# Weight-factor sums of a seven-product feed-forward: added in place by DMAs from GpSimd instead of by GpSimd itself, and the products in another order

## The chip, the cores and the metric

The kernel runs on one core of a Trainium2 chip. The metric is the device time of one execution in microseconds. The engines are TensorE (PE), VectorE (DVE), ScalarE (ACT), GpSimd (POOL) and SyncE (SP); DMAs are issued from SP's queue and, after the change, from POOL's too.

## The reference

A stack of two transformer-like blocks in float32 over 512 tokens of width 1024. What the change touches is the gated feed-forward of the second block, which runs four times (`ffa` and `ffb` in each of two layers, called a0, b0, a1 and b1 here):

```python
def swiglu_2(x, w_gate_up, w_down):      # w_gate_up: 1024 x 5632, w_down: 2816 x 1024
    g, u = jnp.split(x @ w_gate_up, 2, axis=-1)
    return (jax.nn.silu(g) * u) @ w_down

h = h + 0.5 * swiglu_2(rms_norm(h, ffa_norm[i]), ffa_w_gate_up[i], ffa_w_down[i])
```

## The kernel before

A float32 matrix product is made of three matmuls in a faster format: each weight tile is split into a high part "hi" (ScalarE copies it into `whi`, line 427) and a low part "lo" (VectorE subtracts, into `wlo`, line 433), and TensorE adds hi·xh, hi·xl and lo·xh. Weights come by DMA as chunks of 256 columns into three raw buffers of 1 MB (`raws`); SyncE loads them in one written-out order, each when the chunk three before it no longer needs its buffer ("raw free": lo of the last piece; for chunks with sums also "sums", GpSimd's last addition).

Each feed-forward has 11 column chunks of g and u. One or two plain chunks come first (two in a0, one in b0, a1 and b1). All others are *pairs* (g and u of one chunk) that run as seven products instead of eight, in the manner of Strassen and Winograd: the chunk's weights form a two by two grid of quarters (two halves of the 128-column tiles by even and odd row tiles), and the tokens' two halves another. `PRODUCTS` lists the seven: the PSUM bank (X, Y or Z) that a product adds to, and its moving operand, a quarter of X or one of four sums TT. Each product takes one *piece* of g and one of u, a quarter or a sum of quarters of the weight; three pieces are quarters as they are, four are sums. `s_ffn_pool` makes the four sums on GpSimd, from the raw buffer into the small buffers `stmp` (line 2828). A product is 24 matmuls of 256 columns (lines 2496 to 2498). Pieces live in eight quarter-size slots of `whi` and `wlo`, so the hi of a product's pieces can start when the product four before it is done: while product i runs, ScalarE and VectorE split the pieces of product i + 3, in the last four products those of the next pair.

All engines follow an order written out by hand. ScalarE's is `s_pair_act`: it keeps three partial results (copies from PSUM into `E`, line 2557, "kept"), splits, and finishes the previous pair (`s_tail_act`: keep of the seventh product, silu at 2565, high half of the result SD at 2570). VectorE's is `s_pair_dve`: it adds banks into `E` (line 2690: C11, C22, C12), splits, and does its share of the tail. C22 matters most: the seventh product adds to bank X, and line 2486 makes TensorE wait until C22 has read that bank. A feed-forward is cut into four parts (`S_PARTS`) of 3, 3, 3 and 2 chunks. After each part comes the product with `w_down` (SD as the moving operand), which uses the same raw buffers and slots. So there are 39 pairs: parts of three pairs (two in each of the four feed-forwards), of two (the last part everywhere, the first in b0, a1 and b1), and one of a single pair (the first of a0).

## Time and profile before

| | |
|---|---|
| time, median of three runs | 4265.34 us (4258.79 to 4270.14) |
| profiled execution: time, span | 4258.39 us, 4256.6 us |
| PE busy, matmuls | 3933.7 us (92% of the span), 22330 |
| VectorE, ScalarE, GpSimd busy | 2673.6 us (63%), 1571.0 us (37%), 1015.8 us (24%) |
| DMA engines, mean busy share of SP's queue | 25.4% |
| granted TensorE clock, mean | 0.953 |

TensorE's share is high everywhere, so the table does not say where time could go; the waits do. The four stages of the feed-forward lie at 1900 to 2320 us, 2550 to 2980, 3040 to 3470 and 3760 to 4190; in each of them TensorE is busy for 360 to 377 of some 420 to 430 us. A granted clock of 1.00 is 2.4 GHz, 0.50 is 1.2 GHz.

### The profile page before, as it was taken

What the parts mean: (1) busy time and instruction counts of PE and PEld (TensorE: products, weight loads), DVE (VectorE), ACT (ScalarE), POOL (GpSimd) and SP (SyncE); (2) the same over time, 40 slices, a digit from 0 to 9 for tenths busy, and PEclk for the clock granted to TensorE, in tenths of its full rate; (3) what the DMA queues carried; (4) which work ended last, traced back from release to release, by engine and by line L of the source; (5) the groups of instructions that cost most, each with busy time, mean ns of one, the idle gap of its engine ahead of it and who ended that gap; (6) DMA issues with size and microseconds to landing.
All of it is one profiled execution on the core that took longest, in us unless ns stands there. A gap on an engine that the chain in (4) does not pass through costs nothing.

```text
span 4256.6 us, 56108 instructions
## 1 busy us (share of the span) xinstructions
PE 3933.7 (92%) x22330; PEld 3362.5 (79%) x22330; DVE 2673.6 (63%) x3882; ACT 1571.0 (37%) x2617; POOL 1015.8 (24%) x838
## 2 busy tenths in 40 slices
PE   8999999999999899998888998888898899988898
PEld 5788998888788788877887677887788878678886
DVE  6545656565489853356766647667777664676665
ACT  3235443322333232233334453334433342443333
POOL 0035540000022200031332342333233300033321
PEclk9999999999999999999999999999999999999998
DMA  6210005453311142322223112222222232012221
GB/s 207 93 47 1 2 6 183 142 165 113 116 41 64 33 137 89 96 93 70 80 90 97 60 40 84 80 80 94 67 77 90 85 95 81 11 57 95 89 87 65
DMA packets 342911, 351.28 MB, mean 83 GB/s; under 512 B 9595, under 2 KB 338107, under 8 KB 342396
## 3 DMA queue, kind: packets, MB, share of 16 engines
q1 hardware_dynamic: 342652, 347.70, 25.4%
q8 instruction: 179, 2.93, 0.3%
q14 instruction: 80, 0.66, 0.0%
HBM read 345.31 MB, written 2.10 MB: 82 GB/s over the span
## 4 chain that ended last, share of the span: by engine, by line
PE 58%; DVE 18%; ACT 5%; issue 4%; DMA 2%; POOL 0%; DVEq 0%; ACTq 0%
PE ps L449 12%; PE ps L451 12%; PE ps L450 12%; DVE wlo L433 5%; PE ps L2496 4%; PE ps L2497 4%; PE ps L2498 4%; ACT whi L427 3%; PE ps L1646 1%; DMA raw<-in_ffb_w_gate_up 1%; DMA raw<-in_ffa_w_gate_up 1%; PE ps L4041 1%; DVE SDl L2712 1%; DVE E L2690 1%; PE ps L4028 1%
## 5 line engine op out<-in xcount | busy, mean ns | idle before, releaser
L433 DVE TENSOR_TENSOR wlo<-raw,whi 128x512 fp32r<-128x512 f32 (+4 forms) x461 | 679.9, 1494 | 634.3 <-ACT whi L427 633.6
L427 ACT ACTIVATE whi<-raw 128x512 fp32r<-128x512 f32 (+4 forms) x461 | 501.7, 1109 | 1015.6 <-PE ps L451 691.3
L449 PE MATMUL ps<-X,whi 128*128 128x512 f32 x1384 | 554.2, 400 | 18.3 <-DVE wlo L433 11.8
L450 PE MATMUL ps<-X,whi 128*128 128x512 f32 x1384 | 544.9, 394 | 0.0
L451 PE MATMUL ps<-X,wlo 128*128 128x512 f32 x1384 | 544.7, 394 | 0.0
L2496 PE MATMUL ps<-TT,whi 128*128 128x256 f32 x1248 | 387.7, 311 | 158.1 <-DVE E L2690 128.3
L2828 POOL TENSOR_TENSOR stmp<-raw 128x512 f32<-128x512 f32 x156 | 245.9, 1586 | 848.3 <-DMA raw<-in_ffb_w_gate_up 344.0
L2496 PEld LDWEIGHTS ps<-TT,whi 128*128 128x128 f32 x1248 | 267.5, 214 | 168.3 <-DVE E L2690 134.4
L2497 PE MATMUL ps<-TT,whi 128*128 128x256 f32 x1248 | 380.1, 305 | 0.0
L2498 PE MATMUL ps<-TT,wlo 128*128 128x256 f32 x1248 | 379.5, 304 | 0.0
L433 DVE TENSOR_TENSOR wlo<-stmp,whi 128x512 fp32r<-128x512 f32 x312 | 286.4, 961 | 98.5 <-ACT whi L427 98.5
L449 PE MATMUL ps<-SDh,whi 128*128 128x512 f32 x704 | 287.7, 409 | 50.6 <-DVE wlo L433 26.5
L449 PEld LDWEIGHTS ps<-X,whi 128*128 128x128 f32 x1384 | 263.6, 190 | 83.0 <-issue 28.0
L450 PEld LDWEIGHTS ps<-X,whi 128*128 128x128 f32 x1384 | 263.7, 191 | 55.5 <-issue 1.7
L451 PEld LDWEIGHTS ps<-X,wlo 128*128 128x128 f32 x1384 | 263.2, 190 | 56.2
L764 POOL TENSOR_TENSOR sq<-sq,sq 128x512 f32<-128x512 f32 x56 | 80.4, 1435 | 947.1 <-ACT sq L746 947.1
L450 PE MATMUL ps<-SDl,whi 128*128 128x512 f32 x704 | 281.6, 400 | 0.0
L451 PE MATMUL ps<-SDh,wlo 128*128 128x512 f32 x704 | 280.6, 399 | 0.0
L2497 PEld LDWEIGHTS ps<-TT,whi 128*128 128x128 f32 x1248 | 268.1, 215 | 0.0
L2498 PEld LDWEIGHTS ps<-TT,wlo 128*128 128x128 f32 x1248 | 267.3, 214 | 0.0
L2496 PE MATMUL ps<-X,whi 128*128 128x256 f32 x936 | 266.8, 285 | 0.0
L2497 PE MATMUL ps<-X,whi 128*128 128x256 f32 x936 | 266.1, 284 | 0.0
(628 smaller groups left out, 8841.2 us busy)
## 6 DMA issues: line engine op xcount, KB each, us to landing
raw<-in_ffn_w SPq DMA_DIRECT2D x44, 1024.0 KB, 5.4
raw<-in_ffa_w_gate_up SPq DMA_DIRECT2D x44, 1024.0 KB, 5.2
raw<-in_ffb_w_gate_up SPq DMA_DIRECT2D x44, 1024.0 KB, 5.2
mslot<-in_mod_w SPq DMA_DIRECT2D x28, 1024.0 KB, 8.0
raw<-in_mod_w SPq DMA_DIRECT2D x20, 1024.0 KB, 6.1
raw<-in_ffa_w_down SPq DMA_DIRECT2D x24, 768.0 KB, 5.9
raw<-in_ffb_w_down SPq DMA_DIRECT2D x24, 768.0 KB, 6.0
raw<-in_ab_w_in SPq DMA_DIRECT2D x14, 1024.0 KB, 5.3
```

The costliest lines, as they stand in the source:

```text
L427: act.activation(k.target(k.whi, u), k.source(u), ACT.Copy).then_inc(*k.ev.put("act_whi", ("hi", n)))
L433: dve.tensor_tensor(k.target(k.wlo, u), k.source(u), k.target(k.whi, u).bitcast(F32), ALU.subtract).then_inc(*k.ev.put("dve_wlo", ("lo", n ...
L449: pe.matmul(o, wh, xh, start=first, stop=False)
L450: pe.matmul(o, wh, xl, start=False, stop=False)
L451: return pe.matmul(o, wl, xh, start=False, stop=last)
L764: pool.tensor_tensor(acc, k.sq[0][:, :] if m == 1 else acc, k.sq[m % 2][:, :], ALU.add).then_inc(*k.ev.put("pool_sq", ("sqsum", tag, m)))
L1646: ins = pe.matmul(ps[:, hh * 128:hh * 128 + 128], w(hh), x(hh), start=True, stop=True)
L2496: pe.matmul(o, wh[:, kk, :], xx[:, 0, :], start=first, stop=False, skip_group_check=True)
L2497: pe.matmul(o, wh[:, kk, :], xx[:, 1, :], start=False, stop=False, skip_group_check=True)
L2498: ins = pe.matmul(o, wl[:, kk, :], xx[:, 0, :], start=False, stop=last, skip_group_check=True)
L2690: dve.tensor_tensor(e, k.bk.of((st, bank, c))[:, :].rearrange("p (w t) -> p w t", w=2), e, ALU.add).then_inc(*ev.put("dve_ffn", (name, st, ...
L2828: pool.tensor_tensor(k.made(p), a, b, ALU.add if i == 1 else ALU.subtract).then_inc(*ev.put("pool_sum", ("sum", p.n), *([("sums", c2.j)] i ...
```

## The change

The four sums of a pair's weight are no longer made by GpSimd's instructions. GpSimd issues DMAs that add a source to a destination in place (`accum_op=ALU.add`): each takes 128 partitions x 4 x 128 float32 values (256 KB, in rows of 512 bytes) and adds them onto a quarter of the raw buffer. The second piece is quarter (1,0) with (1,1) added; the fifth is (0,0) with (1,0) added, the latter read again from HBM since the buffer's (1,0) is gone (`columns`); the fourth adds (0,0) from HBM to the second; the sixth adds (0,1) to the fourth. A piece that is overwritten has to be split first, so the sums wait for lo: the fifth for lo of the first piece, the fourth for lo of the second, the sixth for lo of the fourth. The `stmp` buffers go, and with them SyncE's wait for "sums".

Since a DMA can add but not subtract, the pieces' signs differ from before; the signs move into TT (a scale of -1 in ScalarE's copy and VectorE's low half) and into the two factors of the gate, each of which changes from tensor_tensor to scalar_tensor_tensor with a constant 1 or -1.

The products change places: ("Y", (1, 0)) is third and ("X", 1) fourth; the third now takes a plain quarter and the fourth a sum. On VectorE the three additions into `E` stand ahead of the splits of their step instead of behind them, and C11 comes a step earlier.

```diff
-        if u.piece in DIRECT:
-            return self.quarter(u.c, *DIRECT[u.piece])
-        return self.made(u)
-
-    def made(self, u):
-        return self.stmp[2 * (u.piece in (2, 5)) + u.w][:, :, :]
+        return self.quarter(u.c, *PLACE[u.piece])
...
+def columns(k, c, m, half):
+
+    src = k.I[c.src[0]]
+    for x in c.src[1]:
+        src = src[x]
+    return src[c.r0:c.r0 + c.nk * 128, c.c0 + m * 128:c.c0 + m * 128 + 128].rearrange(
+        "(k two p) c -> p two k c", two=2, p=128)[:, half, :, :]
...
         sp.wait_ge(*k.ev.at(("raw free", j - NR)))
-        if k.W.list[j - NR].pieces:
-            sp.wait_ge(*k.ev.at(("sums", j - NR)))
...
-DIRECT = {0: (0, 0), 3: (0, 1), 6: (1, 1)}
+PLACE = ((0, 0), (1, 0), (0, 1), (1, 0), (0, 0), (1, 0), (1, 1))
+SUMS = (1, 3, 4, 5)
...
-PRODUCTS = (("X", (0, 0)), ("Z", 0), ("X", 1), ("Y", (1, 0)), ("X", 2), ("Z", (1, 1)), ("X", 3))
+PRODUCTS = (("X", (0, 0)), ("Z", 0), ("Y", (1, 0)), ("X", 1), ("X", 2), ("Z", (1, 1)), ("X", 3))
...
-        if i in (1, 2, 3):
+        if i in (1, 2, 4):
             act.wait_ge(*ev.at(("mm", st, i - 1, c)))
...
     for i in range(7):
+        if i == 3:
+            s_add_dve(k, dve, st, c, "C11", "Y", 2, 3, e[:, 0, :, 0:256])
+        if i == 5:
+            s_add_dve(k, dve, st, c, "C22", "X", 4, 5, e[:, 1, :, 256:512])
+        if i == 6:
+            s_add_dve(k, dve, st, c, "C12", "Z", 5, 4, e[:, 0, :, 256:512])
         if i > 0:
             for n in s_freed(k, st, c, i - 1):
                 split_lo(k, dve, n)
         if tail and i < 3:
             s_tail_dve(k, dve, st, c - 1, i)
-        if i == 4:
-            s_add_dve(k, dve, st, c, "C11", "Y", 3, 2, e[:, 0, :, 0:256])
-        if i == 5:
-            s_add_dve(k, dve, st, c, "C22", "X", 4, 5, e[:, 1, :, 256:512])
         if i == 6:
-            s_add_dve(k, dve, st, c, "C12", "Z", 5, 4, e[:, 0, :, 256:512])
...
+def s_add_pool(k, pool, u, src):
+
+    pool.dma_start(k.quarter(u.c, *PLACE[u.piece]), src, accum_op=ALU.add).then_inc(
+        *k.ev.put(f"d_sum{u.piece}{u.w}", ("sum", u.n), n=16))
...
+        pair = [k.W[(st, what, c)] for what in "gu"]
+        for c2 in pair:
+            pool.wait_ge(*ev.at(("raw", c2.j)))
+            s_add_pool(k, pool, c2.pieces[1], k.quarter(c2, 1, 1))
+        for c2 in pair:
+            pool.wait_ge(*ev.at(("lo", c2.pieces[0].n)))
+            s_add_pool(k, pool, c2.pieces[4], columns(k, c2, 1, 0))
+        for c2 in pair:
+            pool.wait_ge(*ev.at(("lo", c2.pieces[1].n)))
+            s_add_pool(k, pool, c2.pieces[3], columns(k, c2, 0, 0))
+        for c2 in pair:
+            pool.wait_ge(*ev.at(("lo", c2.pieces[3].n)))
+            s_add_pool(k, pool, c2.pieces[5], k.quarter(c2, 0, 1))
```

VectorE, before the change, from the lo of the last piece of the first pair (chunk 3 of a0; its raw buffers are raw1 and raw2) into the next pair (raw0 and raw1); the E rows are C11, C22 and C12:

```order
L433 TENSOR_TENSOR wlo1_61<-raw1_56,whi1_59 128x512
L433 TENSOR_TENSOR wlo1_61<-raw2_57,whi1_59 128x512
L433 TENSOR_TENSOR wlo1_61<-raw0_55,whi1_59 128x512
L433 TENSOR_TENSOR wlo1_61<-raw1_56,whi1_59 128x512
L2690 TENSOR_TENSOR E_1_158<-ps0,E_1_158 128x2x256
L433 TENSOR_TENSOR wlo0_60<-stmp_161,whi0_58 128x512
L433 TENSOR_TENSOR wlo0_60<-stmp_1_162,whi0_58 128x512
L2690 TENSOR_TENSOR E_1_158<-ps5,E_1_158 128x2x256
L433 TENSOR_TENSOR wlo0_60<-stmp_2_163,whi0_58 128x512
L433 TENSOR_TENSOR wlo0_60<-stmp_3_164,whi0_58 128x512
L2690 TENSOR_TENSOR E_1_158<-ps6,E_1_158 128x2x256
```

VectorE, after the change, the same place:

```order
L2693 TENSOR_TENSOR E_1_158<-ps0,E_1_158 128x2x256
L436 TENSOR_TENSOR wlo1_61<-raw1_56,whi1_59 128x512
L436 TENSOR_TENSOR wlo1_61<-raw2_57,whi1_59 128x512
L436 TENSOR_TENSOR wlo1_61<-raw0_55,whi1_59 128x512
L436 TENSOR_TENSOR wlo1_61<-raw1_56,whi1_59 128x512
L2693 TENSOR_TENSOR E_1_158<-ps5,E_1_158 128x2x256
L436 TENSOR_TENSOR wlo0_60<-raw0_55,whi0_58 128x512
L436 TENSOR_TENSOR wlo0_60<-raw1_56,whi0_58 128x512
L2693 TENSOR_TENSOR E_1_158<-ps6,E_1_158 128x2x256
L436 TENSOR_TENSOR wlo0_60<-raw0_55,whi0_58 128x512
L436 TENSOR_TENSOR wlo0_60<-raw1_56,whi0_58 128x512
```

C11 has moved ahead of the last piece's two lo, and C22 ahead of the two lo of the next pair's second piece.

GpSimd, before the change, all that it does for one pair (chunk 4 of a0, g in raw0 and u in raw1), with the semaphores that each waits for (dve_wlo is VectorE's lo, d_raw the load):

```order
L2828 TENSOR_TENSOR stmp_161<-raw0_55 128x512 [waits dve_wlo,d_raw0]
L2828 TENSOR_TENSOR stmp_1_162<-raw1_56 128x512 [waits dve_wlo,d_raw1]
L2828 TENSOR_TENSOR stmp_2_163<-stmp_161,raw0_55 128x512 [waits pool_sum,dve_wlo]
L2828 TENSOR_TENSOR stmp_3_164<-stmp_1_162,raw1_56 128x512 [waits pool_sum,dve_wlo]
L2828 TENSOR_TENSOR stmp_161<-raw0_55 128x512 [waits pool_sum,dve_wlo]
L2828 TENSOR_TENSOR stmp_1_162<-raw1_56 128x512 [waits pool_sum,dve_wlo]
L2828 TENSOR_TENSOR stmp_2_163<-raw0_55,stmp_2_163 128x512 [waits pool_sum,dve_wlo]
L2828 TENSOR_TENSOR stmp_3_164<-raw1_56,stmp_3_164 128x512 [waits pool_sum,dve_wlo]
```

GpSimd, after the change, the same pair:

```order
L2815 DMA raw0_55<-raw0_55 128x4x128 [waits d_raw0]
L2815 DMA raw1_56<-raw1_56 128x4x128 [waits d_raw1]
L2815 DMA raw0_55<-in_ffa_w_gate_up_2 128x4x128 [waits dve_wlo]
L2815 DMA raw1_56<-in_ffa_w_gate_up_2 128x4x128 [waits dve_wlo]
L2815 DMA raw0_55<-in_ffa_w_gate_up_2 128x4x128 [waits dve_wlo]
L2815 DMA raw1_56<-in_ffa_w_gate_up_2 128x4x128 [waits dve_wlo]
L2815 DMA raw0_55<-raw0_55 128x4x128 [waits dve_wlo]
L2815 DMA raw1_56<-raw1_56 128x4x128 [waits dve_wlo]
```

Eight additions have become eight DMA issues with the same count of waits for lo; the second half of the sums no longer waits for GpSimd's own earlier ones but for the lo of a summed piece.

## Rows read from the trace of the kernel before

**Rows 1.** PE's table of waits: line waited for, us in total, times, longest
```profile
PE ps L2496 <- DVE E L2690: 128.3, 30, 7.1
...
PE ps L2496 <- ACT E L2557: 17.3, 5, 4.9
```
**Rows 2.** Timeline of PE: start, duration, instruction, [idle before it <- releaser]
```profile
2127.73 0.28 PE L2496 MATMUL ps<-X,whi 128*128 128x256 f32 x1
...
2130.61 0.28 PE L2496 MATMUL ps<-TT,whi 128*128 128x256 f32 x1
...
2141.03 0.58 PE L2496 MATMUL ps<-TT,whi 128*128 128x256 f32 x1 [4.50 <-DVE E L2690]
...
2170.58 0.58 PE L2496 MATMUL ps<-TT,whi 128*128 128x256 f32 x1 [6.74 <-DVE E L2690]
...
2193.39 0.28 PE L2496 MATMUL ps<-TT,whi 128*128 128x256 f32 x1
...
2587.17 0.58 PE L2496 MATMUL ps<-TT,whi 128*128 128x256 f32 x1 [4.93 <-ACT E L2557]
...
2631.44 0.39 PE L2496 MATMUL ps<-TT,whi 128*128 128x256 f32 x1 [1.16 <-DVE E L2690]
```
**Rows 3.** Stretches: engines' busy time; last three: granted clock, DMA share, GB/s
```profile
2128.00:2136.50 8.50, 8.50 (x72) 8.32 (x70) 3.41 (x6) 3.24 (x6) 1.31 (x2) 1.00 0.69 222
...
2141.00:2146.00 5.00, 4.97 (x24) 4.98 (x25) 4.90 (x5) 0.63 (x1) 5.00 (x4) 0.53 0.00 0
```
**Rows 4.** Timeline of VectorE, the same part of a0
```profile
2113.67 1.28 DVE L433 TENSOR_TENSOR wlo<-stmp,whi 128x512 fp32r<-128x512 f32 x2
...
2120.63 1.28 DVE L433 TENSOR_TENSOR wlo<-stmp,whi 128x512 fp32r<-128x512 f32 x2
...
2129.07 1.90 DVE L433 TENSOR_TENSOR wlo<-raw,whi 128x512 fp32r<-128x512 f32 x3 [0.26 <-ACT whi L427]
...
2135.81 1.22 DVE L433 TENSOR_TENSOR wlo<-raw,whi 128x512 fp32r<-128x512 f32 x1 [4.84 <-ACT whi L427]
...
2137.55 2.82 DVE L433 TENSOR_TENSOR wlo<-stmp,whi 128x512 fp32r<-128x512 f32 x2
...
2140.29 0.68 DVE L2690 TENSOR_TENSOR E<-ps,E 128x512 f32<-128x512 f32 x1
...
2152.71 1.79 DVE L2712 TENSOR_TENSOR SDl<-E,SDh 128x512 fp32r<-128x512 f32 x1
```
**Rows 5.** Timeline of ScalarE, the same part
```profile
2120.41 1.14 ACT L427 ACTIVATE whi<-raw 128x512 fp32r<-128x512 f32 x2
...
2135.14 0.63 ACT L427 ACTIVATE whi<-raw 128x512 fp32r<-128x512 f32 x1 [5.06 <-DMA raw<-in_ffa_w_gate_up]
...
2146.85 0.58 ACT L2557 ACTIVATE E<-ps 128x512 f32<-128x512 f32 x1
...
2164.72 0.63 ACT L427 ACTIVATE whi<-raw 128x512 fp32r<-128x512 f32 x1 [5.39 <-DMA raw<-in_ffa_w_gate_up]
```
**Rows 6.** Timeline of SyncE's DMA issues
```profile
2129.79 0.99 SPq L411 DMA_DIRECT2D raw<-in_ffa_w_gate_up  x2
```
**Rows 7.** Groups of GpSimd by line: count, busy us, mean ns
```profile
L2828 POOL TENSOR_TENSOR stmp<-raw 128x512 f32<-128x512 f32 x156 | 245.9, 1586 | 848.3 <-DMA raw<-in_ffb_w_gate_up 344.0 <-DMA raw<-in_ffa_w_gate_up 343.9 <-DVE wlo L433 160.5
```
**Rows 8.** DMA issues: form, count, KB each, median us to landing
```profile
raw<-in_ffa_w_gate_up SPq DMA_DIRECT2D x44, 1024.0 KB, 5.2
...
raw<-in_uqx SPq DMA_DIRECT2D x4, 256.0 KB, 2.7
```
**Rows 9.** Timeline of VectorE at the start of stage b0
```profile
2581.95 3.42 DVE L433 TENSOR_TENSOR wlo<-raw,whi 128x512 fp32r<-128x512 f32 x2
...
2585.29 0.67 DVE L2779 TENSOR_TENSOR E<-E,ps 128x512 f32<-128x512 f32 x1
...
2593.84 1.90 DVE L433 TENSOR_TENSOR wlo<-raw,whi 128x512 fp32r<-128x512 f32 x3 [2.59 <-ACT whi L427]
```
**Rows 10.** Line 810 by duration: ns min/median/max
```profile
L810 DVE SCALAR_TENSOR_TENSOR h<-dtmp,h x128: 691/693/1785, 1984.8 to 4187.0; 128x512 f32<-128x512 f32 x128
```

More of the change, by code:

```diff
@@ L411, in load_chunk @@
     sp.dma_start(k.raw3(c), src).then_inc(*k.ev.put(f"d_raw{j % NR}", ("raw", j), n=16))
-DIRECT = {0: (0, 0), 3: (0, 1), 6: (1, 1)}
+PLACE = ((0, 0), (1, 0), (0, 1), (1, 0), (0, 0), (1, 0), (1, 1))
+SUMS = (1, 3, 4, 5)
 def split_hi(k, act, n):
     u = k.W.split[n]
-    if u.piece is None or u.piece in DIRECT:
+    if u.piece not in SUMS:
         act.wait_ge(*k.ev.at(("raw", u.c.j)))
@@ L2461, in s_ffn_mem @@
     k.ttmp = [k.sb("ttmp", [128, 4, 256], R0 + (96 + 4 * i) * K) for i in range(2)]
-    k.stmp = [k.sb("stmp", [128, 4, 128], R0 + (104 + 2 * i) * K) for i in range(4)]
     k.dtmp = k.sb("dtmp", [128, L], R0 + 112 * K)
-PRODUCTS = (("X", (0, 0)), ("Z", 0), ("X", 1), ("Y", (1, 0)), ("X", 2), ("Z", (1, 1)), ("X", 3))
+PRODUCTS = (("X", (0, 0)), ("Z", 0), ("Y", (1, 0)), ("X", 1), ("X", 2), ("Z", (1, 1)), ("X", 3))
 def moving(k, x, kk):
@@ L2481, in s_pair_pe @@
     for i, (bank, x) in enumerate(PRODUCTS):
[L2482 to L2483 removed]
+        ps = room(k, pe, (st, bank, c)) if i < 3 else k.bk.of((st, bank, c))
+        if i in (3, 4, 5):
             pe.wait_ge(*ev.at(("kept", st, c, i)))
@@ L2494, in s_pair_pe @@
                 xx = moving(k, x, kk)
-                first, last = i in (0, 1, 3) and w == 0 and kk == 0, kk == 3
+                first, last = i < 3 and w == 0 and kk == 0, kk == 3
                 pe.matmul(o, wh[:, kk, :], xx[:, 0, :], start=first, stop=False, skip_group_check=True)
@@ L2609, in t_act @@
     act.wait_ge(*k.ev.at(("T sums", st, kk)))
-    act.activation(k.TT[:, :, kk, 0, :], k.ttmp[kk % 2][:, :, :], ACT.Copy).then_inc(*k.ev.put("act_x", ("T hi", st, kk)))
+    act.activation(k.TT[:, :, kk, 0, :], k.ttmp[kk % 2][:, :, :], ACT.Copy, scale=-1.0).then_inc(*k.ev.put("act_x", ("T hi", st, kk)))
 def s_ffn_act(k, act, st, norm, tag):
@@ L2680, in t_low_dve @@
     dve.wait_ge(*k.ev.at(("T hi", st, kk)))
-    dve.tensor_tensor(k.TT[:, :, kk, 1, :], k.ttmp[kk % 2][:, :, :], k.TT[:, :, kk, 0, :].bitcast(F32), ALU.subtract).then_inc(
+    dve.scalar_tensor_tensor(k.TT[:, :, kk, 1, :], k.ttmp[kk % 2][:, :, :], -1.0, k.TT[:, :, kk, 0, :].bitcast(F32), ALU.mult,
+                             ALU.subtract).then_inc(
         *k.ev.put("dve_x", ("T", st, kk)))
@@ L2698, in s_scaled_dve @@
         dve.wait_ge(*k.ev.at(x))
-    dve.tensor_tensor(e, e, k.rstd[:, :], ALU.mult).then_inc(*k.ev.put("dve_ffn", ("gr", st, part, 2 * (c - c0) + m)))
+    dve.scalar_tensor_tensor(e, e, (1.0, -1.0)[m], k.rstd[:, :], ALU.mult, ALU.mult).then_inc(
+        *k.ev.put("dve_ffn", ("gr", st, part, 2 * (c - c0) + m)))
 def s_glu_dve(k, dve, st, c, m):
@@ L2705, in s_glu_dve @@
     dve.wait_ge(*k.ev.at(("silu", st, part, 2 * (c - c0) + m)))
-    dve.tensor_tensor(e[:, m, 0, :], e[:, m, 0, :], e[:, m, 1, :], ALU.mult).then_inc(
+    dve.scalar_tensor_tensor(e[:, m, 0, :], e[:, m, 1, :], (1.0, -1.0)[m], e[:, m, 0, :], ALU.mult, ALU.mult).then_inc(
         *k.ev.put("dve_ffn", ("glu", st, part, 2 * (c - c0) + m)))
@@ L2811, in s_ffn_pool @@
     for c in range(S_FFNS[st], 11):
-        g, u = (k.W[(st, what, c)] for what in "gu")
-        for i in (1, 2, 4, 5):
-            for c2 in (g, u):
-                p = c2.pieces[i]
-                if i == 1:
-                    pool.wait_ge(*ev.at(("raw", c2.j)))
-                if i in (1, 2) and c > S_FFNS[st]:
-                    pool.wait_ge(*ev.at(("lo", k.W[(st, "gu"[p.w], c - 1)].pieces[i + 3].n)))
-                if i in (4, 5):
-                    pool.wait_ge(*ev.at(("lo", c2.pieces[i - 3].n)))
-                if i > 1:
-                    pool.wait_ge(*ev.at(("sum", c2.pieces[1 if i == 2 else 2].n)))
-                a, b = {1: (k.quarter(c2, 1, 0), k.quarter(c2, 1, 1)),
-                        2: (k.made(c2.pieces[1]), k.quarter(c2, 0, 0)),
-                        4: (k.quarter(c2, 1, 0), k.quarter(c2, 0, 0)),
-                        5: (k.quarter(c2, 0, 1), k.made(c2.pieces[2]))}[i]
-                pool.tensor_tensor(k.made(p), a, b, ALU.add if i == 1 else ALU.subtract).then_inc(
-                    *ev.put("pool_sum", ("sum", p.n), *([("sums", c2.j)] if i == 5 else [])))
+        pair = [k.W[(st, what, c)] for what in "gu"]
[11 more added lines that the diff above has]
+            s_add_pool(k, pool, c2.pieces[5], k.quarter(c2, 0, 1))
 def hy_mem(k):
```

6 lines of the change are left out of this document (2 added, 4 removed).

## The prediction

> **What bounds the kernel now.** The page comes first: of its five engines TensorE is by far the busiest, so only TensorE's waits can be won back. The table of waits names them: TensorE waits 128.3 us in 30 waits for line 2690, VectorE's additions into E, all of it inside the pair stages, and 17.3 us in five waits for ScalarE's copies into E [rows 1]. The timeline of one part of three pairs shows the pattern [rows 2]. A product of 24 matmuls takes 2.88 us (2127.73 to 2130.61), seven make a pair. Before the seventh product of the first pair TensorE stands still for 4.50 us, in the second pair for 6.74 us, in the third not at all. Going through all pairs, 23 of these waits are over 4 us: two in each of the eight parts of three pairs, one in each of the seven parts of two. A wait costs more than itself: in the 5 us behind it the granted clock is 0.53, the lower level, and the product takes 5.0 us instead of 2.9, while it is 1.00 in a stretch without waits [rows 3]. After a wait of 1.16 us the first matmul takes 0.39 us and not the 0.58 us of those behind a long wait [rows 2].
>
> What is TensorE waiting for? C22, the second L2690 of a pair, frees the X bank for the last product. VectorE's and ScalarE's rows show that it is not late by itself [rows 4, 5]. The weight "u" of the next pair lands at T = 2135.1 (ScalarE's hi starts at 2135.14), then follow lo of its first piece (2135.81), C11, two lo of the second piece (2137.55), whose hi wait on ScalarE for GpSimd's sum, and only then C22 (2140.29) and TensorE (2141.03): T + 5.9. The load itself was issued at 2129.79 [rows 6], when lo of the last piece had freed its buffer, and took 5.3 us.
>
> **What the change does, part by part.**
> *C22 goes ahead of the second piece's lo on VectorE, C11 ahead of the last piece's.* After T remain hi 0.67, lo 0.69, C22 0.68 and 0.06 to TensorE: T + 2.1 in place of T + 5.9. The sixth product ends at 2136.5, so the wait shrinks from 4.5 to 0.7 us, too short to cost the clock. C11 now stands ahead of the lo that frees the raw buffer: 0.7 us later there.
>
> *GpSimd's 312 additions go* (8 per pair; 1.6 to 1.8 us each, this form 1.6 [rows 7]). While they run, VectorE's lo takes 1.41 us (2.82 for two) against 0.64 (1.28 for two, at 2113.67) without, and the SDl subtraction at 2152.71 takes 1.79 [rows 4]. Away from the chain this is worth nothing, TensorE hides it. On the chain it gives 1.1 us back at SDl, which pays for C11.
>
> *The sums are DMAs.* Call D the time from the lo that a sum waits for to its landing. The trace has no such DMA. From below: a plain load of 256 KB takes 2.7 us. From above: a sum reads 512 rows of 512 bytes twice, as many reads as the 1024 rows of a 1 MB load, 5.2 us [rows 8], and if making its descriptors held GpSimd as long as an addition, 1.7 more with the waits around it: 6.9. Neither end is nearer in kind; I take the middle, 4.8. The sum of the second piece of "u" runs beside the next load, which was issued just behind (two issues [rows 6]): a line through the two DMA rows leaves 1.9 us at zero bytes, so 2.9 of the 4.8 is transfer, and sharing can add 0 to 2.9; I take 1.3.
>
> The Trainium skill ("DMA: Bandwidth & Descriptors", on the anatomy of one DMA from GpSimd) gives 2.0 us plus bytes over 436 GB/s, which is 2.6 us for 256 KB, an estimate from that page and close to the lower row; by it the sum below would come to some 4130 us. No run here shows it yet, and it is for a copy, not an addition.
>
> *The chain that the sums make.* They are no longer 1.6 us steps behind each other, they are D long, and each waits for the lo before it: second piece lands, sum (D + 1.3), hi and lo, sum of the fourth piece (D), hi. ScalarE does that hi before it keeps the last product of the old pair, so this keep cannot start before T + s + 2.2, with s = 2D + 1.3 = 10.9 and 2.2 for two hi, a lo and the steps between. From the keep (2146.85 now) to the landing of the following "u" (2164.72) the rows show 17.9 us [rows 5], all of it ScalarE and VectorE taking turns over silu, SD and three pieces; with 1.1 less and 0.7 more, 17.4. So TensorE gets to the second pair's last product at T + s + 2.2 + 17.4 + 2.1 = T + 32.6, now T + 35.5. It would be there at T + 22.3 (T + 2.1 and seven products), so it idles more than now, some 4 us before the sixth product and 6 before the seventh; but it ends sooner. From there to the end of the third pair it needs 25.7 us now (2170.58 to 2196.3), but the sum chain wants s + 16.0 = 26.9 (again s + 2.2, then 10.1 to lo of the sixth piece, two products 5.8, less 2.1). The part's third pair ends at T + 59.5 against T + 61.2: 1.7 gained.
>
> T itself moves. In the first pair of a part lo of the second piece is done at 2114.95, the fourth sum lands at 2119.8, before its hi (2120.41), its lo is done at 2123.2 without GpSimd beside it, the sixth piece's sum lands at 2128.0, and hi, lo, C11 and the freeing lo end at 2130.7 [rows 4, 5]. Now that lo ends at 2129.75: T is 1.0 later (nothing when D is under 3.8). A part of three gains 0.7. In a part of two the second pair is the last: TensorE reaches its sixth product at T + 19.4, lo of that piece is done at T + s + 2.2 + 10.1 = T + 23.2, and a wait of 3.8 us costs the clock 2.1 more. T + 2.1 + 26.9 + 2.1 = T + 31.1 against T + 5.9 + 25.7 = T + 31.6 gains 0.5, less 1.0. (In parts of three this wait is 1.7 in the last pair and costs no clock.)
>
> *X with the second moving operand moves from third to fourth place.* It needs ScalarE's keep of product one. In the first pair of stages b0, a1 and b1 TensorE waits 4.93, 4.71 and 4.71 us for it, in a0 2.65. In b0 it resumes at 2587.17 [rows 2], because VectorE's addition at 2585.29, which that keep comes behind, stood behind two lo of 3.42 us beside GpSimd [rows 9]. Without GpSimd they take 1.3, everything behind them is 2 us ahead, and the product put in front fills 2582.2 to 2585.1: no wait, no slow clock. The lo that frees the buffer is then bound by the sixth piece's sum: 2583.3 + 4.8 + four steps of 0.7 = 2590.8, 3.7 ahead of 2594.5 (the first of the three at 2593.84 [rows 9]). These three parts gain 0.5 + 3.7 = 4.2 each; a0's single first pair some 4.
>
> *Signs* (scalar_tensor_tensor for tensor_tensor, a scale in ScalarE's copy): the new form takes the 0.69 us of the old [rows 10], nothing.
>
> The sum: 8 × 0.7 - 4 × 0.5 + 3 × 4.2 + 4 = 20 us off. The profiled execution took 4258.4 us (span 4256.6), which gives 4238. The median of three runs lies 7 us higher; I say 4240.
>
> **Rivals.** The sum turns on D: one more microsecond costs 5 in a part of three (2 and 2 through s, 1 through T) and 3 in a part of two, 61 us together.
> 1. *Short sums.* At D = 2.7 without sharing s = 6.7 with 1.3: resume at T + 28.4, the third pair bound by TensorE; 7.1 × 8 + 6.5 × 4 + 12.1 × 3 + 5 = 124 off: 4134. For it: the 2.7 us row, and DMA engines that idle while the chain runs (share 0.00 in the second stretch of [rows 3]). Against: each byte is read twice and GpSimd has to make the descriptors.
> 2. *No change that can be told* (0.3%, 13 us, is what the runs can tell): D of 4.9 to 5.3, the break-even being 4.8 + 20/61 = 5.1.
> 3. *Slower by the chain of sums.* Place: hi of the fourth and sixth piece on ScalarE, with the keep, silu and SD copies queued behind, and the following load behind those. From D = 5.1 on it loses; at 6.9, 2.1 × 61 = 128 and the slow clock now in the eight parts of three too, 17, less the 20: 125 us, 4383. For it: the read count above. Against: the fixed part of a DMA is not paid twice. The Trainium skill ("Collectives: The Full Stack", on the bandwidth ceiling) says that a DMA addition reads two sources through one ring and so moves at half a copy's rate; no row here shows it.
> 4. *GpSimd held by its DMAs.* If a DMA held it until the sum lands, eight of 4.8 make 38 us a pair, against 29.6 now (2141.03 to 2170.58): 9 us in each of 39 pairs, near 4600. For it: eight issues a pair stand behind each other on one queue. Against: SyncE issues two loads in 1.0 us [rows 6].
>
> **Chances.** The forecast (D from 4 to 4.9): 0.30. Short sums: 0.18. No change: 0.15. Slower by the chain up to 6.9: 0.25. Beyond that, GpSimd included: 0.12. So faster 0.48, same 0.15, slower 0.37. The range runs from the short sums to the chain at D = 6.9, 4135 to 4383; the forecast's own is 4185 to 4250.
>
> **What would show it.** The DMA table gives D directly (256 KB, GpSimd, 312 issues). Right: TensorE's wait before the first pair's last product is about 1 us with the clock at 1.00 behind it; in second pairs there are two waits, some 4 us for lo of the sixth piece and 6 for C22; ScalarE's hi waits are named after DMAs of raw; VectorE's lo takes 0.69 throughout; the waits for ScalarE's E are gone. Wrong: an issue-to-landing time outside 4 to 4.9, GpSimd's queue rather than the lo before it holding a sum back, loads that take much longer than 5.3 us beside the sums, or TensorE waiting for lo of the second or fourth piece.

## The result, and the profile after

The changed kernel takes 4307.18 us, median of 5 runs (4288.73 to 4311.69), against 4265.34 for the kernel before beside it (4258.29 to 4270.14): a ratio of 1.0088, 95% interval 1.0060 to 1.0117. It is slower by 0.9%, where 0.6% faster was forecast. The profiled execution has a span of 4306.5 us. In its rows line numbers are two or three higher: L430 is hi, L436 lo, L2498 the first of the three matmul lines of a pair, L2559 ScalarE's copies of X and Z into E ("keep"), L2693 VectorE's additions into E, L2815 the DMA sums. Products, pieces and pairs are counted from the first.

From the page: busy time by engine, the queue of GpSimd's DMAs (q0, which the kernel before doesn't have), and DMAs with KB and median us from issue to landing:

```profile
PE 3959.3 (92%) x22330; PEld 3380.5 (78%) x22330; DVE 2469.5 (57%) x3882; ACT 1567.3 (36%) x2617; POOL 906.4 (21%) x838
...
q0 software_dynamic: 164736, 81.81, 16.3%
...
raw<-in_ffa_w_gate_up SPq DMA_DIRECT2D x44, 1024.0 KB, 5.3
...
raw<-raw POOLq DMA_DIRECT2D x156, 256.0 KB, 4.5
...
raw<-in_ffb_w_gate_up POOLq DMA_DIRECT2D x80, 256.0 KB, 6.7
raw<-in_ffa_w_gate_up POOLq DMA_DIRECT2D x76, 256.0 KB, 6.7
```

GpSimd and VectorE are less busy, as they should be: nothing of that helps. A sum within the loaded weight (second and sixth piece) lands 4.5 us after its issue, one whose source is read from HBM (fourth and fifth piece) after 6.7; these are medians over all places in a row of issues, and most of the difference comes from the place, as the run with another order of issues shows below. The loads are as long as before.

TensorE's table of waits (us in total, times, longest):

```profile
PE ps L2498 <- ACT E L2559: 154.1, 65, 5.0
PE ps L452 <- DVE wlo L436: 40.0, 25, 6.2
PE ps L2498 <- DVE E L2693: 29.6, 18, 3.0
```

Against [rows 1] the waits for VectorE's additions fell from 128.3 to 29.6 us, but waits for ScalarE's copies rose from 17.3 us in 5 to 154.1 in 65. The part that [rows 2] showed has them in its second and third pairs; the first rows of products behind a wait, from TensorE's timeline:

```profile
2139.84 0.39 PE L2498 MATMUL ps<-TT,whi 128*128 128x256 f32 x1 [1.68 <-ACT E L2559]
...
2147.51 0.39 PE L2498 MATMUL ps<-TT,whi 128*128 128x256 f32 x1 [1.65 <-DVE E L2693]
...
2162.16 0.39 PE L2498 MATMUL ps<-TT,whi 128*128 128x256 f32 x1 [2.87 <-ACT E L2559]
...
2168.91 0.39 PE L2498 MATMUL ps<-TT,whi 128*128 128x256 f32 x1 [2.40 <-ACT E L2559]
...
2177.26 0.39 PE L2498 MATMUL ps<-TT,whi 128*128 128x256 f32 x1 [0.85 <-DVE E L2693]
...
2191.81 0.58 PE L2498 MATMUL ps<-TT,whi 128*128 128x256 f32 x1 [2.78 <-ACT E L2559]
...
2198.57 0.39 PE L2498 MATMUL ps<-TT,whi 128*128 128x256 f32 x1 [1.27 <-ACT E L2559]
```

The part starts at 2126.50, so these are, in order: fifth and seventh product of the first pair, fourth, fifth and seventh of the second, fourth and fifth of the third. The sixth product, for which a wait had been forecast, has none. ScalarE's timeline says what stands in front of those copies:

```profile
2145.50 1.15 ACT L430 ACTIVATE whi<-raw 128x512 fp32r<-128x512 f32 x2 [5.19 <-DMA raw<-in_ffa_w_gate_up]
...
2155.95 0.63 ACT L430 ACTIVATE whi<-raw 128x512 fp32r<-128x512 f32 x1 [3.72 <-DMA raw<-in_ffa_w_gate_up]
2157.48 0.63 ACT L430 ACTIVATE whi<-raw 128x512 fp32r<-128x512 f32 x1 [0.89 <-DMA raw<-in_ffa_w_gate_up]
2158.01 0.58 ACT L2559 ACTIVATE E<-ps 128x512 f32<-128x512 f32 x1
...
2161.53 0.58 ACT L2559 ACTIVATE E<-ps 128x512 f32<-128x512 f32 x1
...
2166.20 2.17 ACT L430 ACTIVATE whi<-raw 128x512 fp32r<-128x512 f32 x4
2168.28 0.58 ACT L2559 ACTIVATE E<-ps 128x512 f32<-128x512 f32 x1
...
2175.25 1.15 ACT L430 ACTIVATE whi<-raw 128x512 fp32r<-128x512 f32 x2 [5.87 <-DMA raw<-in_ffa_w_gate_up]
```

T, the start of hi of the next "u", is 2145.50. ScalarE then stands still for the fourth piece's sum until 2157.48. Behind that hi come the copy of the old pair's last product (2158.01), silu and SD, the copy of X after the first product (2161.53), for which the fourth product waits (2162.16), four hi of the sixth and seventh piece, and behind these the copy of X after the fourth product (2168.28), for which the fifth waits (2168.91). The last row is the T of the third pair. VectorE's timeline has lo of the second piece of "u" and, at 2166.85, the two lo of the sixth piece:

```profile
2151.22 0.69 DVE L436 TENSOR_TENSOR wlo<-raw,whi 128x512 fp32r<-128x512 f32 x1 [3.17 <-ACT whi L430]
...
2166.85 1.29 DVE L436 TENSOR_TENSOR wlo<-raw,whi 128x512 fp32r<-128x512 f32 x2 [1.70 <-ACT whi L430]
```

The windows view around the third pair's fourth product (columns as in [rows 3]):

```profile
2178.00:2181.00 3.00, 3.00 (x27) 3.00 (x27) 0.39 (x1) 1.05 (x2) 2.73 (x3) 1.00 1.10 125
...
2193.00:2197.00 4.00, 4.00 (x21) 4.00 (x19) 2.30 (x5) 2.16 (x5) 0.00 (x0) 0.50 0.03 3
```

In the first row, behind a wait of 0.85 us, the granted clock is 1.00. After the fourth product's wait of 2.78 us it is 0.50, the 1.2 GHz level; the product takes 5.5 us (2191.81 to 2197.30, which is 2198.57 less the 1.27 of the next wait) in place of 2.9.

**All parts together.** From TensorE's timelines I took, for each of the 16 parts, the time from its first matmul to the start of the seventh product in the first pair (R1) and in the second (R2), and to its end. Means in us over the eight parts of three, the four last parts of two, the three first parts of b0, a1 and b1, and the single pair of a0; "forecast" is what the prediction's steps give (R1 = 16.0 + 1.0 + 2.1, R2 = 17.0 + 32.6, end = 17.0 + 59.5; 17.0 + 31.1; before less 4.2; before less 4):

```
                          three: R1    R2   end | last two: R1   end | first two: end | single: end
before                         22.0  51.5  76.8 |         21.9  47.4 |           62.7 |        24.9
forecast                       19.1  49.6  76.5 |         19.1  48.1 |           58.5 |        20.9
after                          21.0  51.2  82.8 |         20.8  52.5 |           58.6 |        21.5
a old order, GpSimd adds       18.7  48.0  76.7 |         18.8  48.4 |           60.9 |        24.9
d new order, GpSimd adds       18.8  48.8  79.0 |         18.8  49.9 |           59.6 |        21.5
c old order, DMA sums          21.0  51.8  84.3 |         20.8  53.0 |           57.8 |        21.3
e fourth sum first             20.7  49.9  80.4 |         20.7  50.7 |           57.4 |        21.5
h last copy first              21.5  49.3  78.9 |         20.7  49.5 |           55.1 |        21.5
k fourth copy earlier          22.8  53.2  81.4 |         22.6  50.5 |           54.1 |        21.5
p e and k                      22.9  51.8  78.8 |         22.7  49.5 |           52.6 |        21.5
g copies for additions         18.2  45.5  73.4 |         18.4  46.1 |           51.0 |        21.5
f no sums                      18.2  41.3  65.6 |         18.2  42.2 |           47.9 |        21.5
```

After less forecast is 8 × 6.3 + 4 × 4.4 + 3 × 0.1 + 0.6 = 69 us; the spans differ by 4306.5 - 4236.6 = 70. So the miss lies wholly in the parts of three and the last parts of two.

### The profile page after: what moved, and what is told of

Read it like the earlier page. It is cut to its first block, busy times and chain, and to the rows that moved or that the text cites. A ratio compares the mean times of both kernels' runs of the same rounds, so it can differ in the third digit from the quotient of the medians.

```text
span 4306.5 us, 55734 instructions
## 1 busy us (share of the span) xinstructions
PE 3959.3 (92%) x22330; PEld 3380.5 (78%) x22330; DVE 2469.5 (57%) x3882; ACT 1567.3 (36%) x2617; POOL 906.4 (21%) x838
## 3 DMA queue, kind: packets, MB, share of 16 engines
q0 software_dynamic: 164736, 81.81, 16.3%
## 4 chain that ended last, share of the span: by engine, by line
PE 48%; DVE 16%; DMA 12%; ACT 8%; issue 4%; POOL 1%; ACTq 0%; DVEq 0%
PE ps L452 11%; PE ps L454 11%; PE ps L453 11%; DVE wlo L436 4%; DMA raw<-raw 4%; DMA raw<-in_ffb_w_gate_up 4%; DMA raw<-in_ffa_w_gate_up 4%; ACT whi L430 4%; PE ps L2498 2%; PE ps L1649 2%; PE ps L2499 2%; PE ps L2500 2%; ACT E L2559 1%; PE ps L4048 1%; POOL raw L2815 1%
## 5 line engine op out<-in xcount | busy, mean ns | idle before, releaser
L436 DVE TENSOR_TENSOR wlo<-raw,whi 128x512 fp32r<-128x512 f32 (+4 forms) x773 | 801.3, 1060 | 902.6 <-ACT whi L430 902.4
L430 ACT ACTIVATE whi<-raw 128x512 fp32r<-128x512 f32 (+4 forms) x773 | 677.3, 911 | 1281.1 <-PE ps L454 766.3
L2498 PE MATMUL ps<-TT,whi 128*128 128x256 f32 x1248 | 395.9, 317 | 185.8 <-ACT E L2559 154.1
L2498 PEld LDWEIGHTS ps<-TT,whi 128*128 128x128 f32 x1248 | 271.4, 217 | 204.5 <-ACT E L2559 167.9
L2815 POOL DMA_DIRECT2D raw<-raw x156 | 201.2, 1399 | 947.1 <-DMA raw<-in_ffa_w_gate_up 364.3
L2499 PE MATMUL ps<-TT,whi 128*128 128x256 f32 x1248 | 385.6, 309 | 0.0
L2499 PEld LDWEIGHTS ps<-TT,whi 128*128 128x128 f32 x1248 | 272.9, 219 | 0.0
L2498 PE MATMUL ps<-X,whi 128*128 128x256 f32 x936 | 267.0, 285 | 1.9 <-DVE wlo L436 1.9
L2500 PE MATMUL ps<-X,wlo 128*128 128x256 f32 x936 | 265.4, 284 | 0.0
```

The lines of the kernel that those rows point to most:

```text
L430: act.activation(k.target(k.whi, u), k.source(u), ACT.Copy).then_inc(*k.ev.put("act_whi", ("hi", n)))
L436: dve.tensor_tensor(k.target(k.wlo, u), k.source(u), k.target(k.whi, u).bitcast(F32), ALU.subtract).then_inc(*k.ev.put("dve_wlo", ("lo", n ...
L2498: pe.matmul(o, wh[:, kk, :], xx[:, 0, :], start=first, stop=False, skip_group_check=True)
L2499: pe.matmul(o, wh[:, kk, :], xx[:, 1, :], start=False, stop=False, skip_group_check=True)
L2500: ins = pe.matmul(o, wl[:, kk, :], xx[:, 0, :], start=False, stop=last, skip_group_check=True)
L2815: pool.dma_start(k.quarter(u.c, *PLACE[u.piece]), src, accum_op=ALU.add).then_inc(*k.ev.put(f"d_sum{u.piece}{u.w}", ("sum", u.n), n=16))
```

## The experiments

Each is the changed kernel with one edit, unless it says otherwise. Ratios are to the kernel before on the same chip, with 95% intervals; differences between kernels are taken from these ratios, times 4265 us. The changed kernel's own interval is 12 us to either side, and every "off" against it below shares that.

**Is it the order of the products, or the sums?** Three kernels complete a square with the changed one: old or new order, sums by DMA or by GpSimd, the additions into `E` early in all. The old order with DMA sums (with the pieces' places and the copies that go with it):

```
-PRODUCTS = (("X", (0, 0)), ("Z", 0), ("Y", (1, 0)), ("X", 1), ("X", 2), ...
+PRODUCTS = (("X", (0, 0)), ("Z", 0), ("X", 1), ("Y", (1, 0)), ("X", 2), ...
```

> The changed kernel with the products in their old order (X, Z, X with the second operand, Y), so that the fourth sum is again that of the third piece's place; sums are still adding DMAs, VectorE's additions still stand early. Theory of the order (two products behind each other on the X bank, each waiting for a ScalarE copy of that bank): the 154 us of waits for ScalarE's copies fall to under 60 and the time goes under that of the changed kernel by 60 us or more, about 4230. Theory of the sum chain (the latency of the DMA sums sets the pair's period, and the order only sets where TensorE stands): waits move to VectorE's additions, the time stays within 20 us of 4307.

Measured: 4319.98, ratio 1.0125 (1.0096 to 1.0154).

```profile
PE ps L2498 <- ACT E L2559: 175.9, 40, 7.8
```

The theory of the order falls: the waits for copies grow, since now the third product needs the copy that stands behind the hi of a DMA sum. The other theory's time came (16 us above the changed kernel, within the noise), but not its waits: those for VectorE's additions are 42.1 us. And the new order with GpSimd's additions (the sums into buffers of their own, for which the loads wait, as before):

> The changed kernel (new order of products, early additions) with the sums made by GpSimd's own additions, as before the change. Theory of the order: the waits for ScalarE's copies at the two X products stay, over 100 us of them, and the time is near the 4307 of the changed kernel or within 30 us. Theory of the sum chain: steps of 1.6 us instead of about 5 bring each pair forward by some 6 us, the waits for ScalarE's copies fall under 60 us, and the time is at 4200 or below, in spite of VectorE's longer lo beside GpSimd.

Measured: 4269.06, ratio 1.0008 (0.9995 to 1.0021). Neither theory's time came: 34 us under the changed kernel, not over 100. The 127.3 us of waits for copies are those of the theory of the order. With the kernel before and only VectorE's additions moved forward:

```
     for i in range(7):
+        if i == 4:
+            s_add_dve(k, dve, st, c, "C11", ...)    # C22 at 5, C12 at 6 likewise
         if i > 0:
             for n in s_freed(k, st, c, i - 1):
                 split_lo(k, dve, n)
```

> The kernel before with one edit: VectorE's additions C11, C22 and C12 stand ahead of the lo steps of the same turn. GpSimd still adds, the products keep their order. If early additions are worth what the prediction says (TensorE gets its last product at T + 2.1 and not T + 5.9), the wait of 4.5 us at each first pair shrinks to about 1, the keep behind it starts some 6 us earlier and the following load too: 6 us in each of 15 parts, about 90 us off, some 4175 us. If instead the lo steps that now stand later hold back the loads by as much (each lo is 1.4 us beside GpSimd), the time stays within 13 us of 4265.

Measured: 4252.06, ratio 0.9969 (0.9956 to 0.9982): 13 us off, the second case. Its waits for VectorE's additions fall to 44.5 us, those for ScalarE's copies rise to 103.7 in 27: the wait moved there without any DMA.

```profile
PE ps L2496 <- ACT E L2557: 103.7, 27, 4.9
PE ps L2496 <- DVE E L2690: 44.5, 23, 3.5
```

So early additions alone are worth 13 us, and DMA sums cost 34 us in the new order (changed kernel against d) and 67 in the old (c against a). The new order by itself costs 17 us with GpSimd's additions (d against a); the 16 us that it gains with DMA sums (changed kernel against c) are within the noise. In the table, a has R1 3.3 us sooner than the kernel before, but the stretch from R2 to the end takes 28.7 us in place of 25.3, and the parts of three end where they did; in d it takes 30.2. So the end of a part grows without any DMA sum, too.

**What in the sums costs?** First the bounds: no sums, and sums that only copy.

```
-    if u.piece not in SUMS:          # f: every piece waits for its load alone,
+    if True:                         #    and s_ffn_pool issues nothing
-        src, accum_op=ALU.add)       # g
+        src)
```

> The changed kernel without any of the sums: every piece is split straight from a quarter of the loaded weight, so the factor sums are left out of the computation; order, additions and copies stay. If the DMA sums hold the changed kernel back, nearly all of the 154 us of waits for ScalarE's copies goes and the parts of three fall from 82 us to below 72, the kernel to 4150 or less. If the order of the products or the early additions cost by themselves, over half of these waits stay and the time is above 4250.

> The changed kernel with plain copying DMAs in place of the adding ones, with the same rows, sources, issues and waits; what is left out is the addition, a sum's place holds one term only. If reading the destination and adding is what makes a sum some 4.5 us long, issue to landing falls to 2.7 to 3.5 us and the time by 40 us or more, to 4265 or less. If the length comes from GpSimd's issue and the 512-byte rows, the DMA table shows 4 us or more and the time stays within 20 us of 4307.

Measured: f 4094.49 (0.9600, 0.9586 to 0.9614), waits for copies 28.3 us; g 4183.61 (0.9802, 0.9774 to 0.9830), waits for copies 87.8. g's page has, for queue, GpSimd's line (busy us and mean ns) and landing:

```profile
q0 software_dynamic: 24960, 81.81, 6.6%
...
L2815 POOL DMA_DIRECT2D raw<-raw x156 | 116.9, 752 | 959.6 <-DMA raw<-in_ffa_w_gate_up 371.3
...
raw<-raw POOLq DMA_DIRECT2D x156, 256.0 KB, 3.0
...
raw<-in_ffb_w_gate_up POOLq DMA_DIRECT2D x80, 256.0 KB, 4.1
```

The same bytes copied land 1.5 us (within the buffer) and 2.6 us (from HBM) sooner than added, and the kernel is 122 us faster, GpSimd's shorter issues (0.75 us) included: 58 us for each of the 2.1 us between the means (5.6 and 3.5), beside the 61 that the prediction gave for a microsecond of D. f is 208 us under the changed kernel; 86 of that are still lost with copies.

**Which sum is late first?** GpSimd's timeline of the first pair shows four issues in a row, the two of the fifth piece ahead of the fourth's; the row above them, of VectorE's, has the four lo of the first and second piece, which release them:

```profile
2119.87 2.49 DVE L436 TENSOR_TENSOR wlo<-raw,whi 128x512 fp32r<-128x512 f32 x4
```

```profile
2120.85 5.22 POOL L2815 DMA_DIRECT2D raw<-in_ffa_w_gate_up  x4 [7.51 <-DVE wlo L436]
```

```profile
2131.04 0.63 ACT L430 ACTIVATE whi<-raw 128x512 fp32r<-128x512 f32 x1 [0.79 <-DMA raw<-in_ffa_w_gate_up]
```

An issue holds GpSimd 1.3 us. From the end of those lo (2122.36) to hi of the fourth piece of "u" are 8.7 us. So the pairs of issues were exchanged:

```
         for c2 in pair:
-            pool.wait_ge(*ev.at(("lo", c2.pieces[0].n)))
-            s_add_pool(k, pool, c2.pieces[4], columns(k, c2, 1, 0))
+            pool.wait_ge(*ev.at(("lo", c2.pieces[1].n)))
+            s_add_pool(k, pool, c2.pieces[3], columns(k, c2, 0, 0))
```

> The changed kernel with one edit on GpSimd's queue: the two DMA sums of the fourth piece are issued ahead of the two of the fifth. Theory of the queue (the fourth piece's sum is late because four issues of 1.3 us stand in a row and the fifth piece's are ahead): the hi of the fourth piece comes about 2.6 us earlier in every pair, the landing of the next load with it, 2 to 3 us in each of 39 pairs, some 80 us off, 4225. Theory of the order alone: the product before it still waits for ScalarE's copies and the time moves by less than 20 us. If the fifth piece's sum becomes the late one, it gets slower.

Measured: 4275.19, ratio 1.0025 (1.0011 to 1.0039), 27 us off, a third of what the theory of the queue expected and more than the other did.

```profile
raw<-raw POOLq DMA_DIRECT2D x156, 256.0 KB, 5.5
...
raw<-in_ffb_w_gate_up POOLq DMA_DIRECT2D x80, 256.0 KB, 5.9
```

The HBM sums now land after 5.9 us, those within the buffer after 5.5 (4.5 before): the place in a row of issues counts more than the source. Sorted by place (a row being issues that start while the one before still holds GpSimd), the changed kernel's sums within the buffer land 4.4 us after their issue as the first of a row and 5.9 as the second, those from HBM after 5.3, 6.0, 7.0 and 7.6 from first to fourth. In e those that come first take 4.6 us from HBM and 4.5 within the buffer.

In the table e gives 0.3 us at R1 and about 1 in each stretch behind it. In the first pairs of parts of three the fourth piece's second sum lands 2.0 us sooner (2.3 us after the part's start, 4.3 before), but the fifth piece's 4.4 later (5.5 for 1.1), and the sixth piece's, behind whose split the buffer comes free, only 0.5 sooner (10.4 for 10.9). There the row of four is late as a whole, whichever sum stands first; with copies, shorter in issue and in transfer, R1 is 2.8 us earlier.

**What holds the copies on ScalarE?** The copy of the last product, with silu, ahead of the fourth piece's hi (and on VectorE what goes with it):

```
             if c >= S_FFNS[st]:
                 s_pair_act(k, act, st, c, c > max(c0, S_FFNS[st]))
                 if c < c0 + nch - 1:
+                    s_tail_act(k, act, st, c, 0)
                     for n in s_freed(k, st, c, 6):
                         split_hi(k, act, n)
```

> The changed kernel with one edit on ScalarE and VectorE: the copy of the last product of a pair, and the silu and the two VectorE steps behind it, stand ahead of the hi and lo of the next pair's fourth piece, not behind them. Theory of ScalarE's queue (the hi that waits for the fourth DMA sum holds back the copies behind it on ScalarE, and TensorE and the next load wait for those): the copy of the last product starts some 5 us earlier in 24 of 39 pairs, and the time falls by 3 to 5 us in each of the eight parts of three and 2 to 3 in the seven of two, about 50 us, to some 4255; waits for ScalarE's copies fall from 154 us to about 90. Rival (the sums' own length sets the pace, wherever the copies stand): within 15 us of 4307.

Measured: 4250.84, ratio 0.9963 (0.9948 to 0.9977): 53 us off, as the theory of ScalarE's queue says, though 119.6 us of waits for copies stay and not 90. With GpSimd's order exchanged too:

> The copy of the last product ahead of the fourth piece's hi, and besides the fourth piece's sums ahead of the fifth's on GpSimd's queue. If both edits take away waits of their own kind, the gains add: 32 us for the queue on GpSimd and about 50 for that on ScalarE, some 4225. If the two take away one and the same wait, the time is that of the better one alone, about 4255 to 4275.

Measured: 4249.79 (0.9963, 0.9950 to 0.9975): nothing more; the wait that e removes is gone with h already. Then the copy that the fifth product needs:

```
-        if i in (1, 2, 4):                      # copies of products 1, 2, 4, in turns 1, 2, 4
+        for j in {1: (0,), 2: (1, 3)}.get(i, ()):   # the fourth's now in turn 2, ahead of the sixth piece's hi
```

> The changed kernel with one edit on ScalarE: the copy of X after the fourth product stands ahead of the hi of the sixth and seventh piece. Theory (the fifth product, not the sixth, is the one that the chain of sums holds, because it needs this copy, which stands behind those four hi): the fifth product starts about 2 us earlier in second and third pairs (72.7 us after the start of a part of three in its third pair, now some 70), 2 to 4 us with the clock in each of 15 parts, 30 to 50 us off, some 4270. Rival (the fifth product is late only because the fourth is): the fifth product starts within 0.7 us of where it did, the time stays within 13 us of 4307.

Measured: 4272.79, ratio 1.0026 (1.0012 to 1.0040), 26 us off. In the third pair of the part above (which starts at 2123.11 here) the fourth and fifth product begin as follows on TensorE; the second fence has the copies on ScalarE:

```profile
2189.86 0.38 PE L2498 MATMUL ps<-TT,whi 128*128 128x256 f32 x1
...
2194.55 0.39 PE L2498 MATMUL ps<-TT,whi 128*128 128x256 f32 x1 [1.56 <-ACT E L2559]
```

```profile
2193.43 1.06 ACT L2559 ACTIVATE E<-ps 128x512 f32<-128x512 f32 x2
2194.38 2.19 ACT L430 ACTIVATE whi<-raw 128x512 fp32r<-128x512 f32 x4
```

The copy is now done before the four hi. The stretch from R2 to the end falls from 31.6 to 28.2 us in parts of three, from R1 to the end in last parts from 31.7 to 27.9. The price is T: in first pairs the hi of the seventh piece, which frees the buffer, waits for the fourth product, and R1 is 1.8 later.

> The changed kernel with two edits that were each run alone: the fourth piece's sums ahead of the fifth's on GpSimd's queue (32 us off alone), and the copy of X after the fourth product ahead of the sixth and seventh piece's hi (about 28 off alone). If these are the two mis-sized terms and nothing else is, the gains add: some 4247, near the forecast of 4240. If a third part is missing or the two are one wait, it stays at 4262 or above.

Measured: 4243.82, ratio 0.9959 (0.9946 to 0.9972). The gains add (55 us for 27 and 26), and the time (4247 by its ratio) is near that of the forecast; but not by its terms: R1 is 3.8 us later than forecast and the first parts of b0, a1 and b1 are 5.9 shorter.

> Both edits and the copy of the last product ahead of the fourth piece's hi, which alone took 56 us off and together with the order on GpSimd's queue 57. If the copy of the last product is a wait of its own, the time is 20 to 50 us under that of the two edits, 4200 to 4225. If all three act on one chain of sums, it stays within 13 us of 4250.

Measured: 4223.48 (0.9902, 0.9885 to 0.9920): 24 us under p, so the copy of the last product is a wait of its own beside k's. The 79 us off are also just what h (53) and k (26) took off alone. Whether the order on GpSimd's queue still counts beside those two is not shown, since they were not run together without it. Putting the fourth piece's hi still later, behind the copy of the first product, on top of e:

> The fourth piece's sums ahead of the fifth's on GpSimd's queue, and on ScalarE and VectorE the fourth piece's hi and lo behind the copies of the last product of the old pair and of the first of the new one, with the silu and SD steps between. Theory (the fourth product waits for the copy of X after the first, which stands on ScalarE behind the hi that waits for a sum): the fourth product starts 1 to 3 us earlier than with the silu steps alone ahead, and the time goes to 4215 to 4240. Rival: the fourth piece's own lo is now the last to come, the time stays at 4250 or goes above.

Measured: 4277.09 (1.0037, 1.0021 to 1.0053): the rival. The fourth product then starts nearly without a wait, but the fourth piece's lo starts the sixth's sum later, and the fifth product starts 8.4 us after the fourth (6.6 in i).

**Versions without DMA sums.** The old order and GpSimd's additions, with early additions (a) and the copy of the last product first (as in h):

> GpSimd's additions and the old order of products with early additions (4252), and besides the copy of the last product ahead of the fourth piece's hi. If that queue on ScalarE costs with GpSimd's short sums too, 15 to 40 us off, some 4225. If it cost only because a DMA sum was waited for there, no more than 10 us off.

Measured: 4204.45, ratio 0.9882 (0.9860 to 0.9904), 37 us off a: that queue cost with short sums too. And VectorE adding, in the new order (into buffers of their own, for which the loads wait again):

```
...
+    if u.piece == 1:                 # in split_lo: the fourth piece's sum ahead of the second's lo,
+        s_sum_dve(k, dve, u, 3)
     split_lo_only(k, dve, n)
+    if u.piece in (0, 1, 3):         # then the second's, fifth's and sixth's each behind a lo
+        s_sum_dve(k, dve, u, {0: 1, 1: 4, 3: 5}[u.piece])
...
```

> No DMA sums and none on GpSimd: VectorE adds, each sum next to the lo that it follows, with the products of the changed kernel and the copy of the last product ahead of the fourth piece's hi. The kernel without sums took 4094; eight additions of about 0.7 us a pair are 5.6 us in each of 39 pairs, 218 us if all of it lies on the path, 4312; VectorE is busy for 57% of the span, so half to three quarters should hide: 4150 to 4200. Rival: VectorE becomes the engine that is late, and it is no better than 4250.

Measured: 4167.08, ratio 0.9777 (0.9758 to 0.9796), the fastest complete kernel here. Against h, which has the same order and the same copy first, it is 79 us faster.

```profile
PE 3910.2 (94%) x22330; PEld 3338.6 (80%) x22330; DVE 2659.4 (64%) x4194; ACT 1570.5 (38%) x2617; POOL 501.4 (12%) x526
```

Its 312 sums of 0.69 us are 215 us of work, of which some 75 show (n against f, which lacks h's edit); DMA sums showed 208.

> VectorE's sums (4167) with the copy of X after the fourth product ahead of the sixth and seventh piece's hi. There the fifth product starts 5.4 us after the fourth in second pairs and 4.7 in third ones, in place of 2.9. If the copy's place costs there too, 1 to 2 us in each second and third pair, 20 to 40 us off, 4130 to 4150. If the later hi of the sixth and seventh piece hold the next load back by as much, within 13 us of 4167.

Measured: 4249.27 (0.9966, 0.9952 to 0.9979), 81 us slower than n, and neither case. The fifth product does start sooner after the fourth (3.7 us in second pairs, 5.4 in n), but the stretch from R2 to the end stays at some 26 us in parts of three, R1 goes from 18.2 to 23.5, and TensorE waits 119.8 us for VectorE's additions (28.2 in n). With short sums k's edit has its price and no gain by the end of a part.

## Why the prediction was wrong, by its own steps

**Right.** C22: TensorE resumes at 2147.51, T + 2.0 (T + 2.1 forecast). The chain of sums up to the second pair's last product: the copy of the old pair's last product starts at T + 12.5 (2158.01; T + s + 2.2 = T + 13.1 forecast, so s is 10.3 and not 10.9), the next "u" follows 17.2 us later (2175.25; 17.4 forecast), and R1 to R2 takes 30.2 us against 30.5. The waits on the way are others, though: 2.87 us at the fourth product, 2.40 at the fifth and 0.85 at the seventh, in place of some 4 at the sixth and 6 at the seventh. The stretch came out right because the load sets its end, wherever TensorE stands before. The first parts of b0, a1 and b1 are 4.1 us shorter each (4.2 forecast), a0's single pair 3.4 (4). Two lo run in 1.29 us (2128.03), four in 2.49. GpSimd isn't held until its sums land (rival 4): 1.3 us an issue.

**The step that failed** is "the sum chain wants s + 16.0 = 26.9 (again s + 2.2, then 10.1 to lo of the sixth piece, two products 5.8, less 2.1)", the stretch behind the last landing of a part. It measured 31.6. The instant was nearly right: lo of the sixth piece was forecast for T + 23.2 and is done at T + 22.6 in the second pair (2166.85 + 1.29 - 2145.50). But it is the fifth product that starts then, not the sixth, at T + 23.4 (2168.91): it needs the copy of X after the fourth product, which ScalarE makes behind the hi of the sixth and seventh piece. So three products follow, not two, 2.9 us more, and with waits at the fourth and fifth product the clock falls: in third pairs the sixth product starts 4.3 us after the fifth in the mean, 1.4 more than a product takes. The wait at the fourth product was not foreseen either; the prediction followed the copy of X after the first product only into the first pairs of the stages. This is also where "X with the second moving operand moves from third to fourth place" was worked out as a gain alone: the move sets two products with the X bank next to each other, with a copy between them, and the prediction asked only whether the copy before the first came in time. k shows it by taking that copy out of the queue: 28.2, 3.4 of the 4.7 us too much (as a whole k is only 26 us faster, since its R1 and R2 are some 2 us later). In numbers this step is 8 × 4.7 = 38 us in parts of three and 4 × 2.7 = 11 in last parts (31.7 against 26.9 + 2.1): 49 of 69; the term below is 22, and the chain between, 0.3 shorter than forecast, takes 2 back.

**A term of the wrong size** is "T is 1.0 later", from "the fourth sum lands at 2119.8, before its hi". It is some 3.0 later (R1 less the 2.0 behind T, 19.0 against 16.0): 8 × 1.9 + 4 × 1.7 = 22 us. D, the time from the lo that a sum waits for to its landing, was one number, 4.8. In the second pair above it is 5.6 for the fourth piece of "u" (2157.48 less 2151.91, the end of its second piece's lo); but in the first pair, with four issues in a row of 1.3 us, the fourth sum took 8.7 from its lo. The prediction left the row on GpSimd's queue out of D. That the order in this row alone made T late was my reading of the profile after, and e refutes it (0.3 us).

**Rival 3**, slower by the chain on ScalarE, thus is what happened, by its direction and its place (copies queued behind a hi that waits for a sum), but not by a longer s, which is 10.3. Its threshold (D from 5.1) can't be tested as such, since D has no one value.

Of the two pages that the prediction weighed: by the Trainium skill ("DMA: Bandwidth & Descriptors", Anatomy of one DMA) a copy of 256 KB takes 2.6 us, an estimate from its figures. Here g has 3.0 within SBUF, near it, and the adding DMA takes 4.5. The Trainium skill ("Collectives: The Full Stack", The bandwidth ceiling) says of the addition in a ReduceScatter that it reads two sources through one ring and so reaches half a copy's rate. Here the queue's share of the DMA engines was 16.3% with additions and 6.6 with copies, 2.5 times, and the time from issue to landing within the buffer 1.5 times. The rule that spoke against the change was the better guide.

What stays open: how much of a DMA sum's cost is its issue (1.3 against 0.75 us) and how much its transfer, since g changes both; why a sum from HBM that is first in a row takes 5.3 us in the changed kernel and 4.6 in e; and what VectorE's additions are worth against GpSimd's, since the two that have the last copy first (n and j) differ in the order of the products as well.

## What to carry to other kernels

Before moving work that an in-order engine waits for, write down everything behind that wait on its queue and who needs each: here a 5 us sum was not late for its own product but for two copies that stood behind it. When products are reordered on an accumulator bank, check every hand-over of the bank, not only the one that the move was made for. Where sums are a chain, their latency counts: a short addition on an engine with room (VectorE, 0.69 us, busy for 64% of the span) beat a DMA's 4.4 to 7.6 us by 79 us of kernel time (n against h), though the DMA took the work off the engines. And a latency read for one transfer is not that of the fourth in a row.
